# A small projection streamed the other way round, and queries multiplied ahead of the key transposes

## The chip, the cores and the metric

The kernel runs on all 8 cores of one Trainium2 chip. Each core computes 64 of the 512 output tokens, in one launch, without talking to the others. The metric is the device time in microseconds (us) of the slowest core. TensorE is called PE here, VectorE DVE, ScalarE ACT, GpSimd POOL and SyncE SP.

## What is computed

The reference is one layer of a streaming encoder with 512 tokens of width 1024, all in float32. In its first half the normalised and modulated tokens `h` go through one wide input projection:

```
proj = h @ w_in
z, xbc, dt_raw, q, k, v, qi, ki, wi, gate_s, gate_a = split_cols(proj, IN_SIZES)
dt = softplus(dt_raw + dt_bias)                    # 32 columns, all tokens
q  = apply_rope(rms_norm(q, q_g), cos, sin)        # 16 heads of 64, own tokens
k  = apply_rope(rms_norm(k, k_g), cos, sin)        # 4 heads of 64, all tokens
qi, ki = apply_rope(qi), apply_rope(ki)            # 8 heads of 64; 1 of 64 (all tokens)
attn = dsa_attention(q, k, v, qi, ki, wi, topk)    # wi: 8 columns, own tokens
```

The columns `dt_raw`, `ki` and `wi` are the small product: 32 + 64 + 8 = 104 columns of weights. A state-space mixer (from `z`, `xbc`, `dt`) and the attention are merged and projected. The second half picks 128 experts for each token (the 64 tokens' halves lie on 128 partitions, with 64 picks each) and gathers a row of `U` and a row of `V` for each pick.

## The kernel before, in words

Each core holds the tokens up to and with its own as a window of 512 columns, transposed: `xT` is 8 blocks `k` of 128 channels by 512 tokens. The weights come as units of 512 KB. Units of the key-value product have buffers of their own (`kvw`); the others go in a fixed order (`UNITS`) through a ring of 8 buffers, and SP issues the load of unit `i` (`load`, L360) only once the engine that used unit `i - 8` has released it. The order of the work on each engine is written out by hand, and semaphores join the engines; an engine does its instructions strictly in the written order.

The stage around the change, on PE, is this. For `n` of 1 to 3, `ada_group(n + 1)` multiplies four units of the modulation (L1340), `kv(2n, ...)` and `kv(2n + 1, ...)` (L1382) multiply two channel blocks for keys and values, each as three passes of a product that is split in a high and a low part, and `mod_cols` (L1361) turns the modulation into columns, from which DVE and ACT make the next blocks of `h` in place in `xT` (DVE counts them in `h_ready`). PE is followed by ACT, which copies each key-value unit to its high part (`kv_high`, L522) and evacuates the modulation (L538). Then come on PE: the index queries `qi` (`pair`, L1327), the small product (L1421 for `dt` and `ki`, tokens stationary and 96 weight columns moving, 4 token tiles by 8 channel blocks; L1425 for `wi`, own tokens stationary and 4 columns moving), `tile(0)` (L1438, the first of twenty tiles of the convolution input, 24 matmuls each), the transposes of the keys (`prep_t` 0 to 2, L1451 and L1447), the queries `q` (L1327, 8 units), `tile(1)`, the product `c` (L1475), `prep_t(3)` and `prep_t(4)` (L1451, transposes of the queries, which wait for `q_ready`), the transposes of `c` (L1485), and `tile(2)`.

On ACT, `high_part(u)` (L514) copies a tile unit to its high part; POOL subtracts it for the low part (`low_part`, L443). ACT evacuates keys and values (L552, L553), then does `high_part` of tile 1, sine tables, a root, the small product (L562, L563), `qi` and `wi` (L565, L566), softplus (L570 to L573), the first convolution tap (`first_tap(0)`, L581), `high_part` of tile 2, three evacuations of transposed keys (`tp_evac`, L599), and only then the queries (L606) and their root (L608). On DVE, `head_norm` (L887 to L899) and `rope` (L909 to L914) run on the keys, then softplus, `conv(0)` (L956), and `head_norm` and `rope` of the queries, whose end is `q_ready`. SP issues the small weights `w_small` (416 KB) after the last modulation unit (L383).

Of the kernel before, what the change touches and what calls it, by code (L numbers as in the profile page):

```python
# [16 lines left out]
P = 128  # L17
CORES = 8
T, D = 512, 1024
# [120 lines left out]
def build(nc, A):  # L140
# [5 lines left out]
    def at(name, shape, kb, dt=F):  # L146
        return nc.alloc_sbuf_tensor_at(name, shape, dt, offset=BASE + int(kb * KB))
# [54 lines left out]
    wlo = [at("wlo0", [P, UW], 137, R), at("wlo1", [P, UW], 145, R)]  # L202
    ada = [at("ada0", [P, UW], 133), at("ada1", [P, UW], 113)]
    st = at("st", [P, CW], 141)
    mT = at("mT", [P, SSD_H, OWN], 149)
    kk = at("kk", [P, NT, KVH + 1, DH], 157)
    qq = at("qq", [P, HH + IH // 2, DH], 162)
# [58 lines left out]
    with ctx:  # L266
# [76 lines left out]
        @block.sync  # L343
        def _(sp):
            sp.dma_start(cT[:], A["cT"]).then_inc(c_in, 16)

            def load(i):
                if i >= RING:
                    old = UNITS[i - RING]
                    if old in VEC_ORDER:  # L350
                        sp.wait_ge(ada_used, VEC_ORDER[old] + 1)
                    elif old in ROW_ORDER:
                        sp.wait_ge(row_added, ROW_ORDER[old] + 1)
                    elif old in SPLIT:
                        sp.wait_ge(w_lo, SPLIT[old] + 1)
                    elif old in PE_ORDER:
                        sp.wait_ge(unit_used, PE_ORDER[old] + 1)
                    else:
                        sp.wait_ge(*product_done[old[0]])
                sp.dma_start(ring[:, i % RING], A["units"][i]).then_inc(unit_in[i % RING], 16)  # L360

            x3 = A["xT"].rearrange("p (k t) -> p k t", k=NK)
            for k in range(0, NK, 2):
                sp.dma_start(xT[:, k:k + 2], x3[:, k:k + 2]).then_inc(x_in[k // 2], 16)
            for i in range(2):
                load(i)
            sp.dma_start(pack[:, 0:PACK_1], A["pack"][:, 0:PACK_1]).then_inc(first_in, 16)

            def load_kv(j):
                sp.wait_ge(x_in[j], 16)  # L370
                sp.dma_start(kvw[:, j], A["kv"][j]).then_inc(x_in[j], 16)

            load_kv(0)
            early = UNIT_AT["ada0", 2 * NK - 1] + 1
            for i in range(2, early):
                load(i)
                if i % 4 == 3 and i > 4:
                    load_kv(i // 4)
                if i == 7:

                    sp.wait_ge(c_in, 16)
                    sp.dma_start(pack[:, PACK_1:], A["pack"][:, PACK_1:]).then_inc(c_in, 16)
            sp.dma_start(w_small[:], A["w_small"].rearrange("p (k c) -> p k c", k=NK)).then_inc(small_in, 16)  # L383

            for i in range(early, len(UNITS)):
                if UNITS[i] == ("z0", 0):

                    sp.wait_ge(tp_out, 5)
                    sp.dma_start(gssd[:], A["g_ssd"]).then_inc(late_in, 16)
                    sp.dma_start(rows1[:], A["rows1"].rearrange("p (r c) -> p r c", r=2)).then_inc(late_in, 16)  # L390
                    sp.dma_start(rows2[:], A["rows2"].rearrange("p (r c) -> p r c", r=4)).then_inc(late_in, 16)
                if UNITS[i] == ("xs2", 0):

                    sp.wait_ge(tp_out, 9)
                    sp.wait_ge(ix_done, 4)
                    sp.wait_ge(cb_done, 1)
                    sp.wait_ge(w_done, 1)
                    for n in range(len(EARLY)):  # L400
                        sp.dma_start(side[n][:], A["side"][n]).then_inc(side_in, 16)
                if UNITS[i] == ("br_a", 2):

                    sp.wait_ge(pv_done, HH)
                    for n in range(len(EARLY), len(SIDE)):
                        sp.dma_start(side[n][:], A["side"][n]).then_inc(side_in, 16)
                if UNITS[i] == ("pq", 0):

                    sp.wait_ge(y_out, SSD_G)
                    sp.dma_start(subk[:], A["subkeys"].rearrange("p (h n) -> p h n", n=NKEYS)).then_inc(subk_in, 16)  # L410
                load(i)
            sp.wait_ge(out_made, 1)
            sp.dma_start(A["out"], outh[:]).then_inc(out_done, 16)
            sp.wait_ge(out_done, 16)
# [75 lines left out]
        def _(act):  # L490
# [12 lines left out]
            def high_part(u):  # L503

                m = SPLIT[u]
                wait_unit(act, u)

                if m >= 2:
                    act.wait_ge(tile_done, m - 1)
                elif m:  # L510
                    act.wait_ge(kv_done, NK // 2 - 1 + NT)
                else:
                    act.wait_ge(kv_done, NK // 2 - 1)
                act.activation(whi[:, m % 2], unit(u), ACT.Copy).then_inc(w_hi, 1)  # L514
# [35 lines left out]
            for t in range(NT):  # L550
                act.wait_ge(kv_done, NK // 2 + t)
                act.activation(kk[:, t, 0:KVH].rearrange("p h d -> p (h d)"), bank[t][:, 0:256], ACT.Copy).then_inc(kv_out, 1)  # L552
                act.activation(vt[:, t], bank[t][:, 256:512], ACT.Copy).then_inc(kv_out, 1)  # L553
            high_part(tile_unit[1])
            act.wait_ge(rope_arg, 2)
            act.activation(cosT[:], cosT[:], ACT.Sin).then_inc(rope_done, 1)
            act.activation(sinT[:], sinT[:], ACT.Sin).then_inc(rope_done, 1)
            act.wait_ge(mean_done, 1)
            act.activation(sm[:, 32:48], sm[:, 0:16], ACT.Sqrt).then_inc(root_done, 1)
            sm4 = bank[4][:, 0:NT * 96].rearrange("p (t c) -> p t c", t=NT)  # L560
            act.wait_ge(small_done, 1)
            act.activation(kk[:, :, KVH], sm4[:, :, SSD_H:96], ACT.Copy).then_inc(small_out, 1)  # L562
            act.activation(dt[:], sm4[:, :, 0:SSD_H], ACT.Copy).then_inc(small_out, 1)  # L563
            act.wait_ge(qi_done, 1)
            act.activation(qq[:, HH:].rearrange("p h d -> p (h d)"), bank[5][:, 0:256], ACT.Copy).then_inc(qi_out, 1)  # L565
            act.activation(wi[:], bank[5][:, 256:260], ACT.Copy, scale=float(IH ** -0.5)).then_inc(qi_out, 1)  # L566


            act.wait_ge(sp_dve, 1)
# [5 lines left out]
            def first_tap(n):  # L575

                m = NY + n if n < 4 else n - 4
                act.wait_ge(tile_done, n + 1)
                if n >= 2:
                    act.wait_ge(silu_done, n - 1)  # L580
                act.activation(cacc[:, n % 2], bank[n % 2][:], ACT.Identity, scale=convw[:, m, 3:4],  # L581
                               bias=convb[:, m:m + 1]).then_inc(tile_first, 1)
                if 0 < n < len(tile_unit) - 2:
                    high_part(tile_unit[n + 2])
# [14 lines left out]
                act.activation(tp_dst[n], bank[TP_BANK[n]][:, 0:w], ACT.Copy).then_inc(tp_out, 1)  # L599

            first_tap(0)
            high_part(tile_unit[2])
            for n in range(3):
                tp_evac(n)
            act.wait_ge(q_done, 1)
            act.activation(qq[:, 0:HH].rearrange("p h d -> p (h d)"), bank[6][:], ACT.Copy).then_inc(q_out, 1)  # L606
            act.wait_ge(mean_done, 2)
            act.activation(sm[:, 48:56], sm[:, 16:24], ACT.Sqrt).then_inc(root_done, 1)  # L608
            first_tap(1)
            act.wait_ge(c_done, 1)  # L610
            act.activation(ctok[:], bank[3][:], ACT.Copy).then_inc(c_first, 1)
# [172 lines left out]
        def _(dve):  # L784
# [132 lines left out]
            dve.wait_ge(kv_out, 2 * NT)  # L917
            head_norm([(kk[:, t, 0:KVH], KVH * t) for t in range(NT)], 0, NKH, kg)
            dve.wait_ge(rope_done, 2)
            dve.wait_ge(small_out, 2)  # L920
            rope([(kk[:, t], t, (KVH + 1) * t) for t in range(NT)])
            dve.sem_inc(k_ready, 1)

# [377 lines left out]
        def _(pe):  # L1301
# [98 lines left out]
            kv(1, (0,))  # L1400
            mod_cols(1)
            kv(1, (1, 2)).then_inc(kv_done, 1)
            for n in range(1, NK // 2):
                if n + 1 < NK // 2:
                    ada_group(n + 1)
                kv(2 * n, (0,))
                if n + 1 < NK // 2:
                    mod_cols(n + 1)
                kv(2 * n, (1, 2))
                ins = kv(2 * n + 1, range(3))  # L1410
                if n + 1 < NK // 2:
                    ins.then_inc(kv_done, 1)

            pe.wait_ge(mod_out, NK // 2 + 1)
            pe.wait_ge(h_hi, NK + 1)
            for j in range(4):
                pair("qi", j, 4, own, bank[5], 256)
            pe.wait_ge(small_in, 16)
            for t in range(NT):
                for k in range(NK):  # L1420
                    ins = pe.matmul(bank[4][:, 96 * t:96 * t + 96], xT[:, k, t * P:(t + 1) * P], w_small[:, k, 0:96],  # L1421
                                    start=(k == 0), stop=(k == NK - 1))
            for h in range(2):
                for k in range(NK):
                    ins = pe.matmul(lo_hi(bank[5], h)[:, 256:260], own(k), w_small[:, k, 96 + 4 * h:100 + 4 * h],  # L1425
                                    start=(k == 0), stop=(k == NK - 1))
            ins.then_inc(small_done, 1)
            def tile(n):

# [28 lines left out]

            pe.wait_ge(kv_out, 2 * NT)
            tile(0)  # L1460
            pe.wait_ge(small_out, 2)
            pe.wait_ge(k_ready, 1)
            for n in range(3):
                prep_t(n)
            for j in range(8):
                pair("q", j, 8, own, bank[6])
            tile(1)

            pe.wait_ge(tp_out, 2)
# [397 lines left out]
```

## Time and profile before

| what | value |
|---|---|
| device time, median of 3 runs | 573.69 us (570.72 to 612.11) |
| the profiled execution: its time, and its span on the slowest core | 574.42 us, 572.7 us |
| spans of the 8 cores | 555.8 to 572.7 us |
| busy share of the span, slowest core | PE 70%, DVE 55%, POOL 47%, ACT 38% |
| weight units through the ring | 149 of 512 KB, median 6.5 us from issue to landing |

All rows are of core 0, the slowest, unless their group says otherwise. Times are microseconds from the start of the span; a busy time over all instructions of a kind may overlap the next. In a row of a timeline, what stands in brackets is how long the engine had been idle before, and what released it.

### The profile page before, as it was taken

The numbers are of one execution on the slowest core, as the hardware profiler recorded it, in microseconds if no ns is written. First come the engines' busy times: TensorE is split into PE (matmuls) and PEld (weight loads), VectorE is DVE, ScalarE is ACT, GpSimd is POOL, SyncE is SP. The second block draws the span as 40 slices with busy tenths as digits, with TensorE's granted clock in tenths as the row PEclk, the third lists the DMA queues.
The fourth block names the chain that finished last, engine by engine and source line by source line (L and its number), as shares of the span: only waits on it lengthen the run. The fifth ranks groups of instructions, "written<-read, shape, count | busy, mean of one in ns | idle before, by whom it ended". The sixth has DMA issues, their size and how long they took to land.

```text
span 572.7 us, 6447 instructions; the slowest of 8 cores (555.8 to 572.7 us)
## 1 busy us (share of the span) xinstructions
PE 399.2 (70%) x2220; PEld 224.3 (39%) x2220; DVE 313.7 (55%) x765; ACT 218.6 (38%) x365; POOL 269.6 (47%) x197
## 2 busy tenths in 40 slices
PE   0779998999999999999999995000364047206666
PEld 0447865666555665666654673000010011001111
DVE  2567484789886653653450539899952730571000
ACT  4344534675625796699360222311041003001220
POOL 1000302154946676688300005686866775676551
PEclk9989999999989999999999999555587558857999
DMA  8999629863899677679879995989999999999995
GB/s 222 327 341 331 188 70 310 269 205 123 274 306 307 236 267 237 203 246 312 290 246 290 335 332 176 323 230 313 290 320 335 309 305 310 331 310 321 330 316 201
DMA packets 43377, 157.30 MB, mean 275 GB/s; under 512 B 4944, under 2 KB 5072, under 8 KB 43216
## 3 DMA queue, kind: packets, MB, share of 16 engines
q1 hardware_dynamic: 24912, 89.76, 48.0%
q0 software_dynamic: 18432, 67.12, 36.5%
q8 instruction: 18, 0.29, 0.2%
q14 instruction: 15, 0.12, 0.1%
HBM read 156.60 MB, written 0.26 MB: 274 GB/s over the span
## 4 chain that ended last, share of the span: by engine, by line
PE 36%; DMA 19%; POOL 15%; issue 14%; DVE 10%; ACT 5%; SPq 0%; POOLq 0%; DVEq 0%; ACTq 0%
POOL row L485 14%; PE bank L1438 11%; PE bank L1327 7%; DMA row<-V,idx 6%; DMA row<-U,idx 5%; DMA kvw<-kv 3%; DMA ring<-units 3%; PE bank L1536 3%; PE bank L1382 2%; DMA xT<-xT 2%; POOL ada L466 2%; PE bank L1661 1%; PE bank L1421 1%; ACT ring L643 1%; PE bank L1524 1%
## 5 line engine op out<-in xcount | busy, mean ns | idle before, releaser
L1767 PE MATMUL bank<-row,place 128*64 128x512 f32 x256 | 76.8, 698 | 126.7 <-DMA row<-V,idx 124.4
L485 POOL DMA_INDIRECT row<-U,idx x64 | 77.0, 1203 | 104.0 <-DVE idx L1232 71.1
L443 POOL TENSOR_TENSOR wlo<-ring,whi 128x1024 fp32r<-128x1024 f32 x20 | 47.5, 2373 | 129.1 <-ACT whi L514 129.1
L1272 DVE CUSTOM_DVE_ANT_0 row<-row,h 128x1024 f32<-128x1024 f32 x64 | 76.1, 1224 | 37.1 <-DMA row<-U,idx 36.6
L1767 PEld LDWEIGHTS bank<-row,place 128*64 128x64 f32 x256 | 17.7, 152 | 185.3 <-issue 150.3
L485 POOL DMA_INDIRECT row<-V,idx x64 | 70.4, 1100 | 33.5 <-DMA row<-V,idx 18.8
L466 POOL TENSOR_TENSOR ada<-ada,ring 128x1024 f32<-128x1024 f32 x28 | 67.8, 2422 | 23.8 <-ACT ring L643 21.3
L774 ACT ACTIVATE place<-fold,coef 128x64 f32<-128x64 f32 x64 | 21.4, 346 | 138.0 <-PE bank L1767 131.5
L1438 PE MATMUL bank<-hTh,whi 128*128 128x512 f32 x160 | 64.6, 404 | 0.0
L956 DVE SCALAR_TENSOR_TENSOR cacc<-bank,pack,cacc 128x511 f32<-128x511 f32 (+2 forms) x60 | 44.9, 748 | 35.5 <-ACT cacc L581 33.5
L1438 PE MATMUL bank<-hTh,wlo 128*128 128x512 f32 x160 | 62.5, 390 | 0.0
L1438 PE MATMUL bank<-hTl,whi 128*128 128x512 f32 x160 | 62.4, 390 | 0.0
L1327 PE MATMUL bank<-ring,h_last 128*64 128x512 f32 (+1 forms) x192 | 43.1, 576 | 2.1 <-DMA ring<-units 1.9
L1438 PEld LDWEIGHTS bank<-hTh,whi 128*128 128x128 f32 x160 | 30.0, 188 | 19.3 <-issue 13.6
L1438 PEld LDWEIGHTS bank<-hTh,wlo 128*128 128x128 f32 x160 | 30.0, 188 | 6.6
L1438 PEld LDWEIGHTS bank<-hTl,whi 128*128 128x128 f32 x160 | 30.1, 188 | 5.6
L643 ACT ACTIVATE ring<-ring,cT 128x1024 f32<-128x1024 f32 x28 | 30.5, 1138 | 0.1
L514 ACT ACTIVATE whi<-ring 128x1024 fp32r<-128x1024 f32 x20 | 21.0, 1050 | 18.7 <-DMA ring<-units 18.7
L1086 DVE TENSOR_TENSOR xdec<-bank,wS 128x128 f32<-128x128 f32 x64 | 14.0, 281 | 19.7 <-PE bank L1549 16.2
L581 ACT ACTIVATE cacc<-bank,pack 128x512 f32<-128x512 f32 x20 | 15.5, 774 | 19.5 <-PE bank L1438 19.4
L1297 DVE TENSOR_TENSOR outh<-bank,rows 128x512 f32<-128x512 f32 x1 | 0.7, 691 | 37.1 <-PE bank L1767 37.1
L1327 PEld LDWEIGHTS bank<-ring,h_last 128*64 128x64 f32 x192 | 12.6, 137 | 19.5 <-issue 14.0
(343 smaller groups left out, 633.1 us busy)
## 6 DMA issues: line engine op xcount, KB each, us to landing
ring<-units SPq DMA_DIRECT2D x149, 512.0 KB, 6.5
side<-side SPq DMA_DIRECT2D x7, 512.0 KB, 6.1
xT<-xT SPq DMA_DIRECT2D x4, 512.0 KB, 8.8
kvw<-kv SPq DMA_DIRECT2D x4, 512.0 KB, 16.2
rows<-rows SPq DMA_DIRECT2D x1, 1024.0 KB, 7.7
row<-U,idx POOLq DMA_INDIRECT x64, 9.6
row<-V,idx POOLq DMA_INDIRECT x64, 10.3
gssd<-g_ssd SPq DMA_DIRECT2D x1, 512.0 KB, 3.3
```

The costliest lines, as they stand in the source:

```text
L443: pool.tensor_tensor(wlo[m % 2][:], unit(u), whi[:, m % 2].bitcast(F), ALU.subtract).then_inc(w_lo, 1)
L466: pool.tensor_tensor(ada[row % 2][:], ada[row % 2][:], unit(u), ALU.add).then_inc(row_added, 1)
L485: pool.indirect_dma_start(out=rows[n % NB][:], out_offset=None, in_=A[table], in_offset=bass.IndirectOffsetOnAxis(ap=idx[:, s:s + 1], axis ...
L514: act.activation(whi[:, m % 2], unit(u), ACT.Copy).then_inc(w_hi, 1)
L643: act.activation(unit(("row", j)), unit(("row", j)), ACT.Copy, scale=cT[:, j % NK:j % NK + 1]).then_inc(row_scaled, 1)
L774: act.activation(place[:, s % 8], fold[:, 0:OWN], ACT.Copy, scale=coef[:, s:s + 1]).then_inc(placed, 1)
L956: ins = dve.scalar_tensor_tensor(cacc[:, n % 2, k:], bank[n % 2][:, 0:T - k], convw[:, m, 3 - k:4 - k], cacc[:, n % 2, k:], ALU.mult, ALU.add)
L1272: dve.tensor_tensor_reduce(out=r, in0=r, in1=h2[:], scale=1.0, scalar=0.0, op0=ALU.mult, op1=ALU.add, accum_out=dots[:, s:s + 1]).then_inc ...
L1327: ins = pe.matmul(lo_hi(b, h)[:, 0:width], lhs(k), w[:, a, h], start=(k == 0), stop=(k == n * units - 1))
L1438: ins = pe.matmul(bank[n % 2][:], w[:, k], a[:, k], start=(k == 0 and i == 0), stop=(k == NK - 1 and i == 2))
L1536: ins = pe.matmul(bank[5][:], btok[0:n, t, g], xdec[0:n, t], start=(t == 0), stop=(t == NT - 1))
L1767: ins = pe.matmul(lo_hi(bank[2], h), place[:, s % 8], rows[n % NB][:, CW * h:CW * h + CW], start=(s == 0), stop=(s == SLOTS - 1))
```

## The change

The small product is turned round: the 104 columns of `w_small` are stationary and the 512 tokens move, so that `small(k)` is one matmul for each channel block, into 104 partitions of bank 4. Two of them stand ahead of each pair of key-value blocks, and the last two behind. ACT evacuates the result to `smT` between the first and the second tile of keys and values; PE transposes it back in four transposes, and takes `wi` with two matmuls against columns of the identity. `w_small` is issued earlier by SP. The queries' eight units are multiplied right behind `tile(0)`, ahead of the key transposes, and on ACT `high_part` of tile 1 moves behind the evacuations of the small product, the evacuation of the queries ahead of the evacuations of the keys, and `high_part` of tile 2 behind the root of the queries.

```
+    smT = at("smT", [P, T], 141)
 ...
                 if i % 4 == 3 and i > 4:
                     load_kv(i // 4)
+                if i == 11:
+                    sp.dma_start(w_small[:], A["w_small"]...).then_inc(small_in, 16)
 ...
-            sp.dma_start(w_small[:], A["w_small"]...).then_inc(small_in, 16)
 ...  ACT
                 act.activation(vt[:, t], bank[t][:, 256:512], ACT.Copy).then_inc(kv_out, 1)
-            high_part(tile_unit[1])
+                if t == 0:
+                    act.wait_ge(small_done, 1)
+                    act.activation(smT[0:NSMALL], bank[4][0:NSMALL, :], ACT.Copy).then_inc(small_out, 1)
 ...
-            act.wait_ge(small_done, 1)
+            act.wait_ge(small_done, 2)
 ...
             act.activation(wi[:], bank[5][:, 256:260], ACT.Copy, scale=float(IH ** -0.5)).then_inc(qi_out, 1)
+            high_part(tile_unit[1])
 ...
             first_tap(0)
-            high_part(tile_unit[2])
+            act.wait_ge(q_done, 1)
+            act.activation(qq[:, 0:HH].rearrange("p h d -> p (h d)"), bank[6][:], ACT.Copy).then_inc(q_out, 1)
             for n in range(3):
                 tp_evac(n)
-            act.wait_ge(q_done, 1)
-            act.activation(qq[:, 0:HH].rearrange("p h d -> p (h d)"), bank[6][:], ACT.Copy).then_inc(q_out, 1)
             act.wait_ge(mean_done, 2)
             act.activation(sm[:, 48:56], sm[:, 16:24], ACT.Sqrt).then_inc(root_done, 1)
+            high_part(tile_unit[2])
             first_tap(1)
 ...  PE
+            def small(k):
+                return pe.matmul(bank[4][0:NSMALL, :], w_small[:, k], xT[:, k], start=(k == 0), stop=(k == NK - 1))
             for n in range(1, NK // 2):
                 if n + 1 < NK // 2:
                     ada_group(n + 1)
+                if n == 1:
+                    pe.wait_ge(small_in, 16)
+                    pe.wait_ge(mod_out, 2)
+                pe.wait_ge(h_ready, 2 * n)
+                for k in (2 * n - 2, 2 * n - 1):
+                    small(k)
                 kv(2 * n, (0,))
 ...
+            small(NK - 2)
+            small(NK - 1).then_inc(small_done, 1)
 ...
-            pe.wait_ge(small_in, 16)
+            pe.wait_ge(small_out, 1)
             for t in range(NT):
-                for k in range(NK):
-                    ins = pe.matmul(bank[4][:, 96 * t:96 * t + 96], xT[:, k, t * P:(t + 1) * P], w_small[:, k, 0:96], ...)
+                pe.transpose(bank[4][:, NSMALL * t:NSMALL * t + NSMALL], smT[0:NSMALL, t * P:(t + 1) * P], ident[0:NSMALL, 0:NSMALL])
             for h in range(2):
-                for k in range(NK):
-                    ins = pe.matmul(lo_hi(bank[5], h)[:, 256:260], own(k), w_small[:, k, 96 + 4 * h:100 + 4 * h], ...)
+                ins = pe.matmul(lo_hi(bank[5], h)[:, 256:260], smT[0:NSMALL, OWN0:], ident[0:NSMALL, 96 + 4 * h:100 + 4 * h], ...)
 ...
             tile(0)
-            pe.wait_ge(small_out, 2)
+            pe.wait_ge(small_out, 3)
+            for j in range(8):
+                pair("q", j, 8, own, bank[6])
             pe.wait_ge(k_ready, 1)
             for n in range(3):
                 prep_t(n)
-            for j in range(8):
-                pair("q", j, 8, own, bank[6])
             tile(1)
```

## Rows read from the trace of the kernel before

**Rows 1.** The page's chain of waits: shares of the span by engine.

```profile
PE 36%; DMA 19%; POOL 15%; issue 14%; DVE 10%; ACT 5%; SPq 0%; POOLq 0%; DVEq 0%; ACTq 0%
```

**Rows 2.** The chain in order of time: start, length, what held it.

```profile
92.49 1.06 ACT whi L514
...
104.28 5.48 PE bank L1438 x24
...
347.54 1.14 POOL row L485
```

**Rows 3.** Busy time by stretch: PE, weight load, DVE, ACT, POOL; clock; DMA; GB/s.

```profile
38.80:42.00 3.20, 3.20 (x12) 2.30 (x9) 1.46 (x3) 1.33 (x2) 0.00 (x0) 0.50 1.03 351
42.00:60.00 18.00, 17.47 (x101) 13.17 (x100) 13.06 (x39) 8.91 (x14) 1.35 (x1) 1.00 0.85 294
200.00:250.00 50.00, 48.67 (x279) 30.75 (x277) 25.26 (x52) 38.96 (x52) 33.74 (x16) 1.00 0.71 238
```

**Rows 4.** Timeline of PE, core 0: start, length, line, shapes, count, idle before.

```profile
38.84 2.08 PE L1382 MATMUL bank<-whi,hTh 128*128 128x512 f32 x4
...
49.85 0.44 PE L1361 MATMUL bank<-ident,acc 128*128 128x128 f32 x2 [0.53 <-ACT acc L538]
...
60.23 3.67 PE L1327 MATMUL bank<-ring,h_last 128*64 128x256 f32 x32
63.83 7.38 PE L1421 MATMUL bank<-w_small,xT 128*128 128x96 f32 x64
71.14 1.82 PE L1425 MATMUL bank<-w_small,h_last 128*64 128x4 f32 x32
...
78.47 1.03 PE L1451 MATMUL bank<-ident,kk 128*128 128x128 f32 x8
...
80.36 7.04 PE L1327 MATMUL bank<-ring,h_last 128*64 128x512 f32 x32
...
94.57 7.13 PE L1475 MATMUL bank<-ring,h_last 128*128 128x512 f32 x16 [1.51 <-ACT kT L599]
102.97 0.88 PE L1451 MATMUL bank<-ident,qq 128*128 128x128 f32 x6 [1.26 <-DVEq L1036]
```

**Rows 5.** Timeline of ACT, core 0.

```profile
39.38 1.06 ACT L522 ACTIVATE whi<-kvw 128x1024 fp32r<-128x1024 f32 x1 [3.54 <-DMA kvw<-kv]
...
48.46 1.06 ACT L522 ACTIVATE whi<-kvw 128x1024 fp32r<-128x1024 f32 x1 [3.37 <-DMA kvw<-kv]
...
61.52 0.45 ACT L553 ACTIVATE vt<-bank 128x256 f32<-128x256 f32 x1
...
94.89 0.61 ACT L606 ACTIVATE qq<-bank 128x512 f32<-128x512 f32 x1
```

**Rows 6.** Timeline of SP's own queue: when it issues transfers.

```profile
24.77 0.58 SPq L371 DMA_DIRECT2D kvw<-kv  x1
28.35 2.22 SPq L360 DMA_DIRECT2D ring<-units  x4
...
31.31 1.30 SPq L383 DMA_DIRECT2D w_small<-w_small  x1
```

**Rows 7.** Timeline of DVE, core 0.

```profile
71.54 0.25 DVE L893 RECIPROCAL sm<-sm 128x16 f32<-128x16 f32 x1 [6.64 <-ACT sm L559]
...
95.53 0.99 DVE L887 TENSOR_TENSOR hsq<-qq 128x512 f32<-128x512 f32 x1 [6.67 <-ACT qq L606]
...
99.47 2.42 DVE L909 TENSOR_TENSOR rot<-qq,cosT 128x96 f32<-128x96 f32 x1
101.82 0.24 DVE L909 TENSOR_TENSOR rot<-qq,sinT 128x96 f32<-128x96 f32 x1
```

**Rows 8.** Timeline of POOL, core 0.

```profile
99.44 2.34 POOL L443 TENSOR_TENSOR wlo<-ring,whi 128x1024 fp32r<-128x1024 f32 x1 [3.46 <-ACT whi L514]
```

**Rows 9.** Busy time by stretch on core 1, columns as in the third group.

```profile
37.30:44.50 7.20, 5.60 (x18) 3.99 (x15) 3.03 (x6) 3.30 (x5) 0.00 (x0) 0.53 1.01 332
```

More of the change, by code:

```diff
@@ L378, in _ @@
                     load_kv(i // 4)
+                if i == 11:
+                    sp.dma_start(w_small[:], A["w_small"].rearrange("p (k c) -> p k c", k=NK)).then_inc(small_in, 16)
                 if i == 7:
@@ L382, in _ @@
                     sp.dma_start(pack[:, PACK_1:], A["pack"][:, PACK_1:]).then_inc(c_in, 16)
-            sp.dma_start(w_small[:], A["w_small"].rearrange("p (k c) -> p k c", k=NK)).then_inc(small_in, 16)
             for i in range(early, len(UNITS)):
@@ L559, in _ @@
             act.activation(sm[:, 32:48], sm[:, 0:16], ACT.Sqrt).then_inc(root_done, 1)
-            sm4 = bank[4][:, 0:NT * 96].rearrange("p (t c) -> p t c", t=NT)
-            act.wait_ge(small_done, 1)
+            sm4 = bank[4][:, 0:NT * NSMALL].rearrange("p (t c) -> p t c", t=NT)
+            act.wait_ge(small_done, 2)
             act.activation(kk[:, :, KVH], sm4[:, :, SSD_H:96], ACT.Copy).then_inc(small_out, 1)
@@ L919, in _ @@
             dve.wait_ge(rope_done, 2)
-            dve.wait_ge(small_out, 2)
+            dve.wait_ge(small_out, 3)
             rope([(kk[:, t], t, (KVH + 1) * t) for t in range(NT)])
@@ L1417, in _ @@
                 pair("qi", j, 4, own, bank[5], 256)
-            pe.wait_ge(small_in, 16)
+            pe.wait_ge(small_out, 1)
             for t in range(NT):
-                for k in range(NK):
-                    ins = pe.matmul(bank[4][:, 96 * t:96 * t + 96], xT[:, k, t * P:(t + 1) * P], w_small[:, k, 0:96],
-                                    start=(k == 0), stop=(k == NK - 1))
+                pe.transpose(bank[4][:, NSMALL * t:NSMALL * t + NSMALL], smT[0:NSMALL, t * P:(t + 1) * P], ident[0:NSMALL, 0:NSMALL])
             for h in range(2):
-                for k in range(NK):
-                    ins = pe.matmul(lo_hi(bank[5], h)[:, 256:260], own(k), w_small[:, k, 96 + 4 * h:100 + 4 * h],
-                                    start=(k == 0), stop=(k == NK - 1))
+                ins = pe.matmul(lo_hi(bank[5], h)[:, 256:260], smT[0:NSMALL, OWN0:], ident[0:NSMALL, 96 + 4 * h:100 + 4 * h], start=True, stop=True)
             ins.then_inc(small_done, 1)
```

## The prediction

> **What bounds the kernel now.** I read the page's chain of waits first: PE holds 36% of it; DMA, POOL and "issue" follow, which are mostly the expert gathers [rows 1]. The chain in order of time gives the border: from 347.54 us on it goes through POOL's gathers and their landings [rows 2]. The change touches nothing there; it can only bring the gathers' start forward or back. Busy time by stretch comes next. PE works 17.47 of 18 us while keys and values are made, and 48.67 of 50 us in the stretch from 200 us, at full granted clock [rows 3]. So up to 345 us the kernel is bound mainly by PE's own work. What the change is worth is how much earlier `tile(2)` starts on PE, at 104.28 us now [rows 2]: behind that point every engine does the same work in the same order, and what small waits there are hang on PE's own progress through DVE, ACT, POOL and the ring, so they move along. The timelines of the engines from 38 to 104 us give the terms.
>
> Around the change the chain leaves PE: it goes through ACT's high part of tile 2 at 92.49 us [rows 2] and DVE's work on the queries behind it. PE finishes the queries at 80.36 + 7.04 = 87.4 us [rows 4], but ACT evacuates them only at 94.89 us [rows 5], because that high part, waiting for its unit, and three key evacuations stand ahead. That looks like 7.5 us to be had. But PE has other work meanwhile: it idles 1.51 us ahead of `c` and 1.26 us ahead of the query transposes [rows 4]. A better order on ACT can return that much and no more.
>
> **The small product.** Removed are the 7.31 us between 63.83 and 71.14 us, and the `wi` matmuls, 16 in 1.82 us or 0.114 us each: 9.1 us of PE together [rows 4]. Added are 8 matmuls with 512 moving columns in plain float32. The nearest row is the product `c`, 8 matmuls of that form in 7.13 us, 0.89 us each [rows 4]; so 7.1 us. Four transposes go by the key transposes, 8 in 1.03 us: 0.5 us. Two `wi` matmuls are 0.2 us. Sum 7.9 us, a saving of 1.2 us (1.0 to 1.5, the transposes being shorter or waiting on each other). The product stands "beside" the key-value passes in the program's order only: PE has 0.53 us of idle time there [rows 3, 4] and nothing to hide 7 us in, so each pair pushes the passes behind it back by 1.8 us.
>
> One rule speaks against the turned product. By the trace the old form takes 7.3 us for 32 matmuls of 96 columns, and the new one's shapes 7.13 us for 8 of 512 [rows 4]. The Trainium skill, "TensorE: Matmul & The Clock Gate", section "Back-to-back issue gap", lets the gap of an isolated matmul grow with its moving columns, and by that the turned product costs more than the old one. The row of `c` has the very shapes and decides for me; the price of the other case is worked out among the rivals.
>
> **The wait for the small weights.** SP issues `w_small` behind the third key-value unit, which is issued at 24.77 us in 0.58 us; `w_small` takes 1.30 us, so SP is done near 26.7 us, and its next issue was at 28.35 us, held back by the ring [rows 6]. Nothing behind it on SP moves. But it stands in a line that is full: DMA was busy all the time, at 351 GB/s [rows 3]. The third unit reached ACT at 39.38 us and the fourth at 48.46 us [rows 5]; in between five transfers of 512 KB landed, 1.8 us each. The 416 KB of `w_small` are 1.5 us of that: they land near 40.9 us. PE comes to them at 38.84 us [rows 4]. A new wait of 2 us arises, and behind it on PE stand the passes and the modulation columns, for which DVE and ACT wait to make the next blocks. The four ring units and the fourth key-value unit behind `w_small` land 1.5 us later, too; that costs nothing, since PE is 4 us later itself (wait and first pair), and with this cover gone the 1.5 us would show. PE then also finds the modulation evacuated, for which it waited 0.53 us at 49.85 us [rows 4]: that goes.
>
> The array's clock is what I know least. From 38.8 to 42 us core 0 was granted 0.50, the lower of two levels (1.2 GHz) [rows 3], after a stretch with waits for modulation units; on core 1 the like lasted from 37.3 to 44.5 us, at a mean of 0.53 [rows 9]. More idle time ahead may lengthen it. Lower bound for wait and clock together: 1.0 us, if the clock rises where it did, since half-speed work is then what gives way to idle time. Upper bound: 3 us of wait, and a spell like core 1's (7.2 us at half speed, 3.6 us lost, against 1.6 us lost on core 0 now), 5 us. I take 2.0 us, the wait alone, as core 0 is cold there already.
>
> **The order behind it.** Adding up PE: keys and values end at 60.2 + 2.0 + 3 x 1.8 - 0.5 = 67.1 us, the last small pair at 68.9, `qi` (3.6 us) at 72.5, transposes and `wi` at 73.2, `tile(0)` at 78.8, the queries at 85.8, key transposes (2 us) at 87.8, `tile(1)` at 93.4. The keys are evacuated by then, so the 1.51 us ahead of `c` go, and it ends at 100.5 us, where it ended at 101.7.
>
> Is `q_ready` there? ACT now waits for the small product after the first of four key-value tiles, with six evacuations of 0.27 us and all of DVE's key work behind. Small product 68.9, its copy 0.6 (as the queries' [rows 5]), evacuations done at 71.1 us, against 61.97 before [rows 5]. DVE needs 2.9 us from there to its idle time, and a root, before the reciprocal that stood at 71.54 us [rows 7]: 74.3 us, 2.8 us later. So little is lost because ACT's wait for tile 1's unit, which stood ahead of that root, now comes after it. `conv(0)` ended at 95.53 - 6.67 = 88.86 us [rows 7] and will end near 91.7. The queries lie there since 86.5, so DVE goes straight on, and its 7.4 us (95.53 to 102.9) end at 99.1 us. That is before PE's 100.5.
>
> But POOL comes in. The first rotation of the queries took 2.42 us where the next took 0.24 [rows 7], and it lies exactly over POOL's low part of 99.44 us [rows 8]: DVE stood behind POOL. With tile 2's high part moved behind the root, ACT does it at 93.6 us and tile 3's directly after, so two low parts of 2.3 us follow each other from 94.7 us, right over DVE's query work. One collision is in the 7.4 us; a second makes it 101.4 us. I take the middle between one and two, a little under 101 us: of the 1.26 us of idle time 0.9 go, with 0.4 and 1.3 as bounds. The Trainium skill, "SBUF — State Buffer", section "SBUF: two separate sides", calls the ports shared by the two an exclusive lock for a whole instruction; the rotation's row agrees, and by it I would expect both collisions.
>
> **The sum.** -1.2 (product) + 2.0 (wait) - 0.5 (columns) - 1.5 (ahead of `c`) - 0.9 (query transposes) = -2.1 us. The profiled execution took 574.42 us: 572.3. It lies 0.7 us above the median of 573.69, so as a median 571.6 us. At no cost go the moved high parts (tile 1's is due at 87.8 on PE and made near 76 us, tile 2's low part is ready near 97 us for 101) and SP's ring, whose buffers the queries release 1.6 us sooner.
>
> **The rivals.** First, the chain taken at its word: queries evacuated 7.5 us sooner bring everything behind forward by about 7 us, 567 us. For it speaks that the chain runs there [rows 2]; against it that PE idles 2.8 us in all [rows 4]. Chance 0.12.
>
> Second, slower than before: at `small(0)` PE waits for `w_small` and stays at half clock for long. The other terms together save 4.1 us (4.5 without a second collision), so it decides once wait and lost clock pass 4.1 us. With 3 us of wait and a cold spell over the small pair and all twelve groups of passes behind it, 3 to 5 us more work than now, it comes to 6 to 8 us: 576 to 578 us. For it: core 1's spell [rows 9]. Against: on core 0 it ended at 42 us with PE busy throughout [rows 3]. Chance 0.15.
>
> Third, DVE becomes the bound of `tile(2)`: the keys held by the small product, and both collisions and more, leave `q_ready` at 101.5 to 102.5 us. The gain is 0.5 to 1.5 us: 573 us. Chance 0.20.
>
> Fourth, the turned product is no cheaper: if streamed columns set its price, 4096 in place of 3072 make 7.3 into 9.8 us, 2.6 us more than in the sum: 574 us. The skill's section on the issue gap, above, is that rule. Chance 0.05.
>
> My own case keeps 0.48.
>
> **Range and chances.** With the bounds of wait and clock my case runs from a gain of 3.5 to a loss of 1 us: 570 to 575. Repeated executions add about 2 us either way (570.72, 573.69 and 574.42 in the table of times), the more as the slowest of eight cores counts and these end 17 us apart. With part of the first and the second rival the range is 566 to 577 us. Two per cent, about what a measurement of this kernel can tell from no change, is 11.5 us; no case reaches it. 0.05 for faster is for the gathers' luck on top of the first rival, 0.04 for slower for a cold clock that spreads, 0.91 for within.
>
> **What would show it.** Right: small matmuls of 0.89 us in pairs between the passes; PE idle some 2 us for `w_small` near 39 us; keys and values ended near 67 us; no idle time ahead of `c`; under 1 us of it for `q_ready`; `tile(2)` near 102 us. Wrong: `tile(2)` before 99 or after 104 us, a granted clock of 0.50 beyond 45 us, small matmuls over 1 us at full clock, or a shift at 104 us that is gone at 345 us.

## The result, and the profile after

The changed kernel took 574.45 us (median of 20 runs, 573.06 to 576.11) against 573.67 us for the kernel before in the same comparison. The ratio is 1.0029, with a 95% interval of 1.0015 to 1.0043: slower by 1.7 us, inside 2%, where a gain of 2.1 us was forecast. In some executions the cores of one die are granted a lower clock; these count in the medians but not in the ratios, and as the profiled execution of experiment e5 became one after 130 us, its last mark is missing in the table below. The time lies in the forecast range; the sign is wrong.

The profiled execution of the changed kernel has core 4 as its slowest. The page's first line and its chain by engine:

```profile
span 573.5 us, 6305 instructions; the slowest of 8 cores (555.0 to 573.5 us)
...
PE 35%; DMA 22%; POOL 13%; DVE 13%; issue 11%; ACT 5%; SPq 0%; POOLq 0%; DVEq 0%; ACTq 0%
```

DVE's share of the chain has gone from 10% [rows 1] to 13%. That is the first hint. The timeline of PE on core 4 says what each part of the change did:

```profile
39.13 3.74 PE L1410 MATMUL bank<-xT,w_small 128*104 128x512 f32 x4 [2.13 <-DMA w_small<-w_small]
...
66.22 1.88 PE L1410 MATMUL bank<-xT,w_small 128*104 128x512 f32 x4
68.03 3.67 PE L1332 MATMUL bank<-ring,h_last 128*64 128x256 f32 x32
71.63 0.58 PE L1437 MATMUL bank<-ident,smT 104*128 104x104 f32 x4
72.14 0.29 PE L1439 MATMUL bank<-ident,smT 104*64 104x4 f32 x4
...
92.94 7.03 PE L1488 MATMUL bank<-ring,h_last 128*128 128x512 f32 x16
102.08 0.88 PE L1464 MATMUL bank<-ident,qq 128*128 128x128 f32 x6 [2.11 <-DVEq L1041]
```

The wait for `w_small` is there, 2.13 us. A pair of small matmuls takes 1.81 us to the next start (66.22 to 68.03), 3.74 us where the clock is low. The transposes and `wi` take 0.8 us. The idle time ahead of `c` [rows 4] is gone. But the idle time ahead of the query transposes, 1.26 us before [rows 4], has grown to 2.11 us instead of going. What DVE and POOL did then, in their timelines on core 4:

```profile
92.93 0.68 DVE L892 TENSOR_TENSOR hsq<-qq 128x512 f32<-128x512 f32 x1
...
96.56 2.29 DVE L914 TENSOR_TENSOR rot<-qq,cosT 128x96 f32<-128x96 f32 x1
98.78 2.39 DVE L914 TENSOR_TENSOR rot<-qq,sinT 128x96 f32<-128x96 f32 x1
101.09 0.25 DVE L914 TENSOR_TENSOR rot<-qq,cosT 128x96 f32<-128x96 f32 x1
...
95.87 5.19 POOL L445 TENSOR_TENSOR wlo<-ring,whi 128x1024 fp32r<-128x1024 f32 x2 [16.81 <-ACT whi L516]
```

Two of the four rotations now take over 2.2 us, where there was one [rows 7], and they lie over two low parts of POOL in a row, where there was one [rows 8]. And DVE starts on the queries, which ACT has evacuated at 86.0 us, only at 92.93, because it comes from the keys late and still has `conv(0)` to do, which ends at 93.0 us on this core. ACT's timeline shows where that begins:

```profile
66.01 0.38 ACT L555 ACTIVATE vt<-bank 128x256 f32<-128x256 f32 x1
68.13 0.60 ACT L558 ACTIVATE smT<-bank 104x512 f32<-104x512 f32 x1 [1.74 <-PE bank L1410]
68.63 0.38 ACT L554 ACTIVATE kk<-bank 128x256 f32<-128x256 f32 x1
```

The single cores differ by several microseconds from one execution to the next, so for everything that follows I took the same marks from the timelines of all eight cores and averaged them. In us, from the profiled execution of each kernel (`k_ready` and `q_ready` are the ends of DVE's last rotation instruction; "idle" is PE's idle time ahead of the query transposes; the last column is the first matmul of the product keys, 0.6 us behind which the expert choice begins):

```
                      kv end  k_ready  queries  q_ready  c start  idle  tile(2)  product keys
before                 59.2    76.9     79.5    101.2    93.1    0.95   102.4    340.3
after                  65.8    81.3     77.5    101.5    92.3    2.24   103.1    341.6
e1 turned only         65.9    85.7     89.5    111.5   103.5    0.88   112.8    350.6
e2 order only          58.6    77.1     77.5     96.0    92.3    0.00   100.5    338.0
e3 copy behind         66.0    79.8     77.6    100.0    92.5    0.70   101.3    339.2
e4 small from n = 2    63.4    78.8     75.0     99.0    89.8    2.34   100.3    338.9
e5 one collision       66.1    81.6     77.7     99.6    92.3    0.33   100.8
e6 queries first       65.9    81.4     77.5     95.2    92.2    0.00   100.4    339.2
e7 all four edits      63.3    77.1     74.9     91.3    89.6    0.00    97.8    336.0
e8 order again         58.6    77.0     77.1     95.9    91.9    0.00   100.1    338.6
```

Before to after, PE reaches `c` 0.7 us and the query transposes 1.0 us sooner, as its work shrank and its waits moved. Then it idles 1.3 us more for `q_ready`, and `tile(2)` starts 0.7 us later. The remaining 0.4 us are the array's clock: from the first query transpose to `tile(2)` PE takes 1.52 us on the mean, 1.10 us before. By stretch, core 3 of the changed kernel and core 3 of the kernel before, with the granted clock as the third number from the right:

```profile
101.90:105.20 3.30, 3.29 (x13) 3.10 (x14) 2.25 (x3) 1.73 (x5) 0.00 (x0) 0.50 0.14 56
```

```profile
103.00:107.00 4.00, 3.38 (x20) 2.99 (x21) 3.28 (x8) 2.66 (x7) 0.00 (x0) 1.00 0.45 128
```

Behind the longer wait for `q_ready` the clock fell to the lower level on six of the eight cores of the changed kernel; behind the shorter wait in the kernel before it stayed at 1.00 on all of them. It costs time behind the start of `tile(2)` as well: from there to the next product, 24 matmuls, PE takes 6.41 us on the mean of the changed kernel and 5.64 us in the kernel before, so 0.8 us more. The product keys come 1.4 us later, the end 1.7 us. From `tile(2)` to the product keys all kernels take 237.5 to 238.8 us: what happens at 100 us arrives at 340 us, within some 0.6 us either way.

### The profile page after: what moved, and what is told of

It reads as the page before. It is cut to its first block, busy times and chain, and to the rows that moved or that the text cites. A ratio compares the mean times of both kernels' runs of the same rounds, so it can differ in the third digit from the quotient of the medians.

```text
span 573.5 us, 6305 instructions; the slowest of 8 cores (555.0 to 573.5 us)
## 1 busy us (share of the span) xinstructions
PE 398.9 (70%) x2148; PEld 220.9 (39%) x2148; DVE 317.0 (55%) x765; ACT 219.0 (38%) x366; POOL 271.7 (47%) x197
## 4 chain that ended last, share of the span: by engine, by line
PE 35%; DMA 22%; POOL 13%; DVE 13%; issue 11%; ACT 5%; SPq 0%; POOLq 0%; DVEq 0%; ACTq 0%
POOL row L487 11%; PE bank L1451 10%; DMA row<-V,idx 10%; DMA row<-U,idx 6%; PE bank L1332 6%; PE bank L1387 3%; DMA w_small<-w_small 3%; PE bank L1549 3%; POOL ada L468 2%; PE bank L1410 2%; DMA xT<-xT 2%; DVE rot L914 2%; PE bank L1780 2%; DMA ring<-units 1%; PE bank L1674 1%
## 5 line engine op out<-in xcount | busy, mean ns | idle before, releaser
L1780 PE MATMUL bank<-row,place 128*64 128x512 f32 x256 | 76.9, 706 | 138.0 <-DMA row<-V,idx 135.5
L487 POOL DMA_INDIRECT row<-U,idx x64 | 81.7, 1277 | 101.0 <-DVE idx L1237 71.2
L487 POOL DMA_INDIRECT row<-V,idx x64 | 67.1, 1048 | 34.9 <-DMA row<-V,idx 22.3
L961 DVE SCALAR_TENSOR_TENSOR cacc<-bank,pack,cacc 128x511 f32<-128x511 f32 (+2 forms) x60 | 44.9, 749 | 36.2 <-ACT cacc L586 34.2
```

What stands on the lines that cost most here:

```text
L487: pool.indirect_dma_start(out=rows[n % NB][:], out_offset=None, in_=A[table], in_offset=bass.IndirectOffsetOnAxis(ap=idx[:, s:s + 1], axis ...
L961: ins = dve.scalar_tensor_tensor(cacc[:, n % 2, k:], bank[n % 2][:, 0:T - k], convw[:, m, 3 - k:4 - k], cacc[:, n % 2, k:], ALU.mult, ALU.add)
L1780: ins = pe.matmul(lo_hi(bank[2], h), place[:, s % 8], rows[n % NB][:, CW * h:CW * h + CW], start=(s == 0), stop=(s == SLOTS - 1))
```

## The experiments

I held two theories against each other. **D**: DVE's chain from the keys to `q_ready` has become the bound of `tile(2)`. **P**: the loss is PE's own, the wait and the low clock at `small(0)`.

### The two halves of the change alone

e1 keeps the turned product and undoes the order of queries and high parts:

```
 ACT  +            high_part(tile_unit[1])      # again ahead of the sine tables
 ACT  +            high_part(tile_unit[2])      # again ahead of the key evacuations and the queries
 PE                key transposes, then q       # as before
```

> The changed kernel with its second half undone: the small product is turned and w_small issued early, but keys are transposed ahead of the queries and ACT's high parts stand where they stood before. Theory D (DVE's key and query chain bounds tile(2), because keys and values end 6.6 us later on the mean of the cores): k_ready moves from 76.9 to about 81 us, the queries come later, tile(2) at 104 to 105 us against 102.4, ratio to the kernel before 1.003 to 1.006. Theory P (the loss is PE's wait and cold clock at small(0)): 1.003 as well. Theory N (the turned product is harmless and the order does the damage): 1.000.

Measured: 1.016 (1.009 to 1.023), `tile(2)` at 112.8 us. A loss had been expected by D and by P, but `tile(2)` is 10 us later and not 2. PE and ACT of core 0 show why, and last ACT of core 0 in the kernel before:

```profile
86.83 1.94 PE L1464 MATMUL bank<-ident,kk 128*128 128x128 f32 x8 [8.89 <-DVEq L927]
```

```profile
69.80 0.43 ACT L555 ACTIVATE vt<-bank 128x256 f32<-128x256 f32 x1
76.25 1.06 ACT L516 ACTIVATE whi<-ring 128x1024 fp32r<-128x1024 f32 x1 [6.02 <-DMA ring<-units]
...
80.29 0.21 ACT L564 ACTIVATE sm<-sm 128x16 f32<-128x16 f32 x1
```

```profile
67.25 1.06 ACT L514 ACTIVATE whi<-ring 128x1024 fp32r<-128x1024 f32 x1 [5.28 <-DMA ring<-units]
```

ACT stands 6.02 us at the high part of tile 1, whose unit can only be loaded once `qi` has released a buffer. That wait is hardly longer than before (5.28 us), but it begins later, since `qi` now comes after the longer stretch of passes. The keys' root is behind it, then `k_ready`, which comes at 85.7 instead of 76.9 us. PE, with the small product no longer between `qi` and the keys, is at the key transposes as early as before (77.9 us; 78.47 us in the kernel before, without a wait [rows 4]), and idles 8.89 us ahead of them. So the order half is what makes the turned half bearable: without it, the turn costs 9 us.

e2 is the other half, on the kernel before:

```
 ACT  -            high_part(tile_unit[1])   ->  behind the evacuation of wi
 ACT  -            high_part(tile_unit[2])   ->  behind the root of the queries
 ACT               evacuation of q ahead of the key evacuations
 PE   +            q right behind tile(0), key transposes behind q
```

> The kernel before with only the second half: queries ahead of the key transposes on PE, and the three moves on ACT. Keys and values end where they did (59.2 us), k_ready at 76.9 us, conv(0) at 88.1. Theory D: queries evacuated near 85.5, q_ready at 95.5 to 97.1 us, before PE's arrival at about 99.5; no idle time ahead of c or of the query transposes, tile(2) about 1.6 us earlier on the mean of the cores, ratio 0.996 to 0.998. Theory P: the same. Theory N: 1.003.

Measured: 0.9945 (0.9905 to 0.9984); once more, in another comparison:

> The kernel before with the order of the queries alone, once more, beside the kernel with all four edits on the same chip. Expected as in its first run: tile(2) at 100.5 us, ratio 0.993 to 0.997. If the turned product is worth something once nothing waits for it, this is 1 to 2.5 us slower than the kernel with all edits; if not, they are equal.

0.9976 (0.9945 to 1.0007), a little above the ratio expected. `tile(2)` is 2.0 and 2.4 us earlier, and PE has no wait left; PE on core 4 of e2:

```profile
99.86 0.82 PE L1451 MATMUL bank<-ident,qq 128*128 128x128 f32 x6
```

The order is a gain. Of the 2.0 and 2.4 us, 0.6 stand already at the end of keys and values, up to which e2 and the kernel before are the same program; the other 1.4 and 1.8 us are about all of the idle time that the cores had (0.69 us ahead of `c` and 0.95 us here, on the mean). So the loss comes with the turned product: on top of the order it costs 2.7 us at `tile(2)` (103.1 against 100.5 us in e2).

### Where the turned product loses

e3 moves one instruction and its wait on ACT:

```
             for t in range(NT):
                 ... kk, vt of tile t
-                if t == 0:
-                    act.wait_ge(small_done, 1)
-                    act.activation(smT...)
+            act.wait_ge(small_done, 1)
+            act.activation(smT...)
```

> The changed kernel with one move on ACT: the copy to smT, and its wait for the small product, stand behind all four evacuations of keys and values. PE's matmuls stay as they are until q_ready. Theory D: k_ready and q_ready about 2.3 us earlier (79 and 99.2 us), PE's idle time ahead of the query transposes falls from 2.2 to under 0.5 us, ratio to the kernel before about 0.999 (1.003 less 2.2 us). Theory P: the order on ACT does not matter, ratio 1.003.

Measured: 0.9951 (0.9925 to 0.9976), a larger gain than was expected, and larger than the marks give: `tile(2)` and the product keys come 1.1 us ahead of the kernel before, which is a ratio of 0.998. What the rest of the gain is stays open. PE's own marks stay (queries at 77.6, `c` at 92.5 us), and PE's idle time falls from 2.24 to 0.70 us. ACT and PE on core 6:

```profile
67.28 0.46 ACT L555 ACTIVATE vt<-bank 128x256 f32<-128x256 f32 x1
67.82 0.60 ACT L557 ACTIVATE smT<-bank 104x512 f32<-104x512 f32 x1
...
71.41 0.22 ACT L562 ACTIVATE sm<-sm 128x16 f32<-128x16 f32 x1
```

```profile
100.11 0.87 PE L1463 MATMUL bank<-ident,qq 128*128 128x128 f32 x6 [0.72 <-DVEq L1040]
```

That falsifies P as the whole cause: nothing of PE's wait or clock at `small(0)` changed. `k_ready` moved by 1.5 us only, not 2.3: the copy, 0.60 us, still stands ahead of the sine tables and the keys' root.

e4 takes away P's cause:

```
-                if n == 1: wait for w_small;  two small matmuls in every round
+                if n == 2: wait for w_small;  small(0) to small(3) in n = 2, two in n = 3
```

> The changed kernel with no small matmuls in the round n = 1: four stand in n = 2, two in n = 3, two behind. The wait for w_small (1.6 to 2.3 us) is gone. Theory P: PE's clock stays up or recovers as in the kernel before, keys and values end 2 to 3 us earlier (63 to 64 us), ratio 0.998 to 0.999. Theory D: the same time for keys and values, and since DVE's chain hangs on their end, q_ready moves by the same 2 to 3 us, but PE still idles 2 us there; ratio 0.998 to 0.999 too. A rival (the clock falls anyway): keys and values end under 1.5 us earlier, 1.001.

Measured: 0.9981 (0.9944 to 1.0019), which does not part it from no change. The marks do: keys and values end 2.4 us earlier, and PE still idles 2.34 us at the query transposes, as D said. `tile(2)` comes at 100.3 us, 2.8 us sooner than in the changed kernel. PE on core 2, and the clock of the changed kernel on core 4 in the stretch of the first small pair:

```profile
46.47 3.68 PE L1410 MATMUL bank<-xT,w_small 128*104 128x512 f32 x8
```

```profile
36.90:39.10 2.20, 0.10 (x4) 0.00 (x0) 0.41 (x1) 1.33 (x2) 0.00 (x0) 0.84 1.02 340
39.10:44.90 5.80, 5.77 (x11) 3.12 (x12) 0.81 (x1) 0.00 (x0) 0.00 (x0) 0.50 1.00 330
```

Four small matmuls in 3.68 us at full clock (1.00 from 46.4 to 50.2 us), against 3.74 us for two at 1.2 GHz. So P is true too, for 2.4 us of PE's time, but DVE moves along with the keys and PE runs into the same wait. The two theories name two links of one chain: the late end of keys and values delays DVE, and DVE delays PE.

### What holds DVE

e5 leaves PE and DVE alone and moves POOL's second low part out of the way:

```
 ACT               first_tap(1)
-                  high_part(tile_unit[3])
                   evacuation of c
+                  high_part(tile_unit[3])
```

> The changed kernel with one move on ACT: the high part of tile 3 stands behind the evacuation of c instead of behind the first tap of tile 1, so that POOL's low part of tile 3 falls after the queries' rotation. PE and DVE keep their order. Theory D: one of the two rotations of 2.3 us on DVE falls to 0.25, q_ready 1.7 to 2.0 us earlier (99.6 us on the mean), PE's idle time ahead of the query transposes from 2.2 to about 0.4 us, tile(2) near 101.3 us, ratio about 0.3 points under the changed kernel's 1.003. If POOL's ports had nothing to do with it: no change of the rotations, ratio 1.003.

Measured: 1.0001 (0.9969 to 1.0032), too wide for a verdict by time; the marks are clear. DVE, POOL and PE on core 0:

```profile
97.39 2.29 DVE L915 TENSOR_TENSOR rot<-qq,cosT 128x96 f32<-128x96 f32 x1
99.61 0.24 DVE L915 TENSOR_TENSOR rot<-qq,sinT 128x96 f32<-128x96 f32 x1
...
96.69 2.87 POOL L445 TENSOR_TENSOR wlo<-ring,whi 128x1024 fp32r<-128x1024 f32 x1 [17.27 <-ACT whi L516]
102.04 2.41 POOL L445 TENSOR_TENSOR wlo<-ring,whi 128x1024 fp32r<-128x1024 f32 x1 [2.47 <-ACT whi L516]
...
100.76 0.87 PE L1465 MATMUL bank<-ident,qq 128*128 128x128 f32 x6 [0.39 <-DVEq L1042]
```

One long rotation instead of two; `q_ready` 1.9 us earlier, PE's idle time 0.33 instead of 2.24 us. The collision with POOL is shown as a cause, at 1.9 us. `tile(2)` comes 2.3 us sooner than in the changed kernel, 0.4 more than that, since without the long wait the granted clock stays at 1.00 on all eight cores from 98 to 120 us.

e6 takes 4.6 us of other work out from ahead of the queries on DVE:

```
-            rr = tri * ad;  conv(0)
             head_norm and rope of the queries;  q_ready
+            conv(0);  rr = tri * ad
             conv(1)
```

> The changed kernel with one move on DVE: normalisation and rotation of the queries stand ahead of conv(0) and of the segment products (rr), 4.6 us of work, which now follow. Theory D: q_ready 4 to 5 us earlier (96.5 to 97.5 us), no idle time on PE ahead of the query transposes, tile(2) near 100.9 us (conv(0), on which it waits, ends near 99.5), ratio 0.3 to 0.4 points under 1.003. A rival: conv(0) or the table loads on ACT become the new wait ahead of tile(2), which then stays at 103 us.

Measured: 0.9982 (0.9956 to 1.0008), `q_ready` at 95.2 us, `tile(2)` at 100.4. `q_ready` is 6.3 us earlier, more than expected, and only 4.5 of them are the moved work: with DVE on the queries sooner, only one of POOL's low parts lies over them, and from the start on them to `q_ready` DVE takes 7.2 us on the mean instead of 9.0. So this edit takes away a collision too. The rival did not come: `conv(0)` ends at 97.6 us on the mean. DVE on core 6:

```profile
88.50 0.69 DVE L892 TENSOR_TENSOR hsq<-qq 128x512 f32<-128x512 f32 x1
...
95.58 2.32 DVE L959 SCALAR_TENSOR_TENSOR cacc<-bank,pack,cacc 128x511 f32<-128x511 f32 x3 [0.16 <-DVE qq L919]
```

### All four edits

> The changed kernel with all four edits together: small matmuls from n = 2 on, copy to smT behind the four key-value evacuations, tile 3's high part behind c, queries first on DVE. PE has no wait left between the modulation units and tile(2): keys and values end at 63.4 us, tile(2) at 97.9 us on the mean of the cores, 4.5 us ahead of the kernel before; ratio 0.991 to 0.993. By it the turned product is worth 1 to 2.5 us on top of the order alone. A rival (gains at 100 us are given back by the ring and the gathers): ratio as the order alone.

Measured: 566.85 us, ratio 0.9913 (0.9891 to 0.9936), the fastest kernel of this study: about 5 us under the kernel before. `tile(2)` starts at 97.8 us on the mean, where 97.9 was expected, and no wait is left on PE between the modulation and it; the longest waits of PE from 28 to 345 us on core 6 (total, times, longest) are old ones:

```profile
PE bank L1332 <- DMA ring<-units: 2.7, 2, 1.9
PE bank L1345 <- DMA ring<-units: 2.3, 2, 1.7
PE bank L1601 <- ACT pts L711: 2.0, 2, 1.1
```

The turned product is then worth 2.3 to 2.7 us at `tile(2)` on top of the order. By time, e7's interval lies clear under e8's, which ran beside it, and overlaps e2's, from the other comparison. The marks of the single cores take it apart. From the end of keys and values to the queries PE takes 11.63 to 11.66 us on all cores of the turned kernel, and 18.26 us on most cores of e2 and e8; six small matmuls of 0.905 us, 5.43 us, stand ahead now. 18.26 - 11.63 - 5.43 is 1.2 us, the product's own worth. Six matmuls move the end of keys and values by 4.7 us only, 0.8 us less than they take. Filled waits on the modulation and the clock (from 32 to 50 us its mean is under 1.00 on five cores of e2 and on two of e7) can both be in that; no run parts them. The rest, some 0.4 us on the mean, is a surprise: on three cores of e2 and one of e8 the same stretch takes 19.9 us. PE on core 4 of e2, by stretch, with the clock as the third number from the right:

```profile
62.00:71.00 9.00, 9.00 (x98) 8.88 (x96) 4.18 (x11) 1.35 (x2) 0.00 (x0) 1.00 0.85 240
71.00:74.00 3.00, 3.00 (x10) 2.41 (x10) 2.08 (x17) 2.79 (x6) 0.89 (x1) 0.54 0.00 0
```

PE is busy without a gap, yet right behind the old small product the granted clock is the lower one.

## Why the prediction was wrong

**What bounds.** Right in outline: the gathers did not change, and a shift at `tile(2)` arrives at the product keys. Wrong in what follows from it. PE "bound by its own work" held before; it is no property of the stage. This change shortened PE's work behind the keys and lengthened the work ahead of them, and so handed the bound to DVE.

**The idle time to be had.** The terms -1.5 and -0.9 were read on core 0, the slowest in that execution. On the mean of the cores the two waits were 0.69 and 0.95 us, 1.64 instead of 2.77 us; core 2 and core 6 had none ahead of `c`. Mis-sized by 1.1 us, by reading one core.

**The small product.** 1.2 us saved was forecast and 1.2 us measured; the new pieces cost what the rows said (0.905 us a matmul against 0.89, transposes and `wi` 0.8 against 0.7 us). The rival that let the streamed columns set the price, so that the product would have cost more than before, did not come for these shapes, as the row of `c` said.

**The wait for `w_small`.** 2.0 us forecast; 1.25 to 2.32 us on the eight cores, 1.92 on the mean. Right. The clock on top was left at nothing and was not nothing: on core 4 it stayed at 1.2 GHz from 39.1 to 44.9 us. Keys and values ended 6.6 us later on the mean (6.9 forecast). That wait and clock together were worth 2.4 us is shown by e4.

**The query transposes.** This is the step that failed. Forecast: a gain of 0.9 us, with 0.35 us of idle time left. Measured: 2.24 us of idle time, a loss of 1.3 us against the mean before. Its parts: `k_ready` came at 81.3 us (4.4 us later than before on the mean, where I had made DVE's key work 2.8 us later), so `conv(0)` ended at 92.5 us, not 91.7; and between one and two collisions with POOL I took the middle where two came, on all eight cores, 9.0 us from the start on the queries to `q_ready` instead of 7.4. So `q_ready` came at 101.5 us, 0.6 later than the "little under 101" of the sum. (The 0.9 us are the middle of the bounds of gain; the middle of the sum's own 99.1 and 101.4 us would have been 100.3 us. With both collisions the sum had 101.4 us, close to what came, and the term was still a gain of 0.4 us.) PE was there at 99.4 us, 1.1 ahead of the sum's 100.5.

The sign, though, hangs on what the forecast was measured from: against the kernel before, on the mean of the cores, PE moved forward by 1.0 us (1.2 forecast), and `q_ready` back by 0.3 us, where I had it come 2 us sooner than core 0's 102.9. The section "SBUF: two separate sides" of "SBUF — State Buffer" in the Trainium skill, by which each of the two low parts would lock DVE's rotation out, was the better guide; e5 agrees, with 1.9 us. I had bounded this term by 0.4 and 1.3 us of gain, so a loss lay outside; nothing excluded it. Nor had I a term for the clock behind that wait, which took another 0.4 us ahead of `tile(2)` and 0.8 us behind its start.

**The rivals.** The third, DVE as the bound, is the mechanism that came, with `q_ready` at 101.5 us as it said; it was priced as a gain of 0.5 to 1.5 us because it leaned on core 0's `tile(2)` at 104.3 where the mean was 102.4. The second is true in part: wait and clock were 2.4 us, not over 4.1, but the wait stands in the chain that ends in `q_ready`, and e4, without it, has `tile(2)` 2.1 us ahead of the kernel before. No one link made the loss: e3, e4, e5 and e6 each take one away, and each has `tile(2)` ahead of the kernel before. The first, the chain taken at its word, fell: the queries were evacuated about 8 us sooner, and in e2, where nothing stands against it, `tile(2)` gained 2.0 to 2.4 us, about the idle time that PE had.

**What stays open.** Of the 1.7 us at the end, 0.7 are accounted for at `tile(2)` and 0.8 by the clock right behind its start. The rest lies within the scatter of the later stage between kernels (237.5 to 238.8 us), and no run here isolates it. Why the clock fell on six cores and not on the other two is open, and so is the part of e3's gain that its marks do not show.

## What to carry to other kernels

Before a change on the busiest engine, write down for each wait behind it not only how long it is now but how late the waited-for engine would come after the change: idle time that "can only shrink" grew here, as the producer moved back (0.3 us) while the consumer moved forward (1.0 us). Read waits on all cores, since one core's waits were 1.7 times the mean. Where an instruction of one engine is seen to hold up another's, as POOL's low part of 2.35 us did DVE's rotation (2.3 us instead of 0.24), moving the one is a change to the other, to be priced at its whole length. And a wait on PE can cost more than its own length, by the clock behind it (here 1.3 us of added wait, and 1.2 us of clock).

## What was not expected of the hardware

ACT's wait for one unit cost nothing in the kernel before, where PE had the small product to do meanwhile. In e1 a wait of nearly the same length, begun later, held up the keys' root, DVE and then PE (8.89 us). The issue of `w_small` took SP 1.30 us on core 0 before [rows 6], but 0.65 us on core 4, where it took 0.54 us at its new place, so its place does not explain the 1.30 us.

The low clock followed waits of 2 us, though not all of them. In the stretch from 32 to 50 us its mean was 0.81 or 0.91 on every core of the changed kernel, on five of eight in the kernel before, and on one of eight in e4, with the wait for `w_small` taken out. Behind the wait for `q_ready` it fell on six cores of the changed kernel, but only on three of e4, whose waits were as long (2.34 us on the mean). And it came without any wait, on single cores, behind the run of 64 matmuls of 96 columns and 32 of 4 columns, at 1.6 us a time (core 4 of e2, above; core 7 of the kernel before has the same 1.6 us); on the sixteen cores of the changed kernel and e7 it did not.
